# Second output projection: two groups of seven block products per pair instead of one

## What was changed

Pairs 3 and 4 (`TWO`) get a second group of seven, A, B, C, V1 to V4, over row tiles 4 to 7. It leads: A, V1 start the banks, and a, v1 add to them, so that the corrections are done once for both groups, after the second product of each kind. The pieces L2, L3, R2, R3 fall away. The weights of the second group have two buffers of their own, `extra`, in the place of `hboth`; its row sums are `m2shi`, `m2slo`, made in `branch` 2. Transposes, their parts and the squares of `xres` are given other places in the order. The core of the diff:

```diff
+TWO = (3, 4)
+SECOND = {"A": "a", "B": "b", "C": "c", "V1": "v1", "V2": "v2", "V3": "v3", "V4": "v4"}
...
+def entry_two(kind, n, ops, p):
+    order = []
+    for op, own in zip(ops, ("A", "a", "V1", "v1")):
+        order += [(kind, n, op), ("pair", p, own)]
+    return order + [("pair", p, op) for op in ("V2", "v2", "B", "b", "V3", "v3", "C", "c", "V4", "v4")]
+
+def leading(p, op):
+    return op.upper() if p in TWO else op
...
 def plain(p, side, first=2, last=8):
-    return [("pair", p, (side, n)) for n in range(first, last)]
+    return [("pair", p, (side, n)) for n in range(4 if p in TWO else first, last)]
...
-FLAT += entry("branch", 3, (4, 5, 6, 7), 3) + plain(3, "L") + plain(3, "R", 2, 4)
-FLAT += entry("pair", 3, LAST_OF_R, 4) + plain(4, "L") + plain(4, "R")
+FLAT += entry_two("branch", 3, (4, 5, 6, 7), 3) + plain(3, "L")
+FLAT += entry_two("pair", 3, LAST_OF_R, 4) + plain(4, "L") + plain(4, "R")
...
+def loads_of(kind, n):
+    if kind != "pair":
+        return range(4)
+    return [load for load in PAIR_LOADS if load[1] != 1] if n in TWO else PAIR_LOADS
+
+RING = [(kind, n, what) for kind, n in LOAD_ORDER for what in loads_of(kind, n)]
...
+def slot_free(kind, n, what):
+    return unit_done(*RING[RING_AT[kind, n, what] - 4])
...
-               ("pair", 3, ("L", 3)): G_MERGED + 6, ("pair", 4, ("L", 3)): G_H2, ("pair", 4, ("L", 6)): G_H2 + 2,
+               ("pair", 3, ("L", 5)): G_MERGED + 6, ("pair", 4, ("L", 4)): G_H2, ("pair", 4, ("L", 6)): G_H2 + 2,
...
-              ("pair", 2, ("L", 6)): G_MERGED, ("pair", 2, ("R", 3)): G_MERGED + 2, ("branch", 3, 4): G_MERGED + 4,
-              ("pair", 3, ("L", 6)): G_MERGED + 6, ("pair", 4, ("L", 6)): G_H2, ("pair", 4, ("R", 3)): G_H2 + 2,
+              ("pair", 2, ("L", 6)): G_MERGED, ("pair", 2, ("R", 3)): G_MERGED + 2, ("pair", 3, "a"): G_MERGED + 4,
+              ("pair", 3, ("L", 6)): G_MERGED + 6, ("pair", 4, ("L", 6)): G_H2, ("pair", 4, ("R", 4)): G_H2 + 2,
...
+        extra = [place(f"extra{k}", [P, 4, CW], at=o_h + 16384 * k) for k in range(2)]
...
+            def extra_load(p, w, c0, k):
+                src = w[CW:2 * CW, c0 + k * CW:c0 + (k + 1) * CW]
+                if p == 3:
+                    sp.wait_ge(m2_ready, 1)
+                else:
+                    sp.wait_ge(lo_ready, done_of("pair", p - 1, ("V4", "C")[k]))
+                sp.dma_start(extra[k][:], src.rearrange("(k p) n -> p k n", p=P)).then_inc(extra_in[k], 16)
...
-            for p in range(2):
-                pair_loads(3 + p, t["w_out_2"][0], 2 * p * CW)
+            for k in range(2):
+                extra_load(3, wo2, 0, k)
+            for side, r in loads_of("pair", 3)[:-1]:
+                pair_load(3, wo2, 0, side, r)
+            for k in range(2):
+                extra_load(4, wo2, 2 * CW, k)
+            pair_load(3, wo2, 0, *loads_of("pair", 3)[-1])
+            pair_loads(4, wo2, 2 * CW)
...
-                if (kind, n, op) == ("pair", 4, ("R", 2)):
+                if (kind, n, op) == ("pair", 4, "v4"):
                     h2_squares(0)
-                if (kind, n, op) == ("pair", 4, ("R", 5)):
+                if (kind, n, op) == ("pair", 4, ("L", 5)):
                     h2_squares(1)
...
+                    if op == "A":
+                        second_sum("V1", n)
+                        second_sum("V3", n)
+                    if op == "A" and n == 4:
+                        h2_add(0)
                     if op == "v1":
-                        pair_sum("v2", PAIR_TURN[n], n)
+                        pair_sum("v2", n)
+                    if op == "V1":
+                        second_sum("V2", n)
                     if op == "v2":
-                        pair_sum("v4", PAIR_TURN[n], n)
-                    if op == "v3":
+                        pair_sum("v4", n)
+                    if op == "V2":
+                        second_sum("V4", n)
+                    if op == leading(n, "v3"):
                         without_u2(n)
...
-                    if op == "c" and n == 4:
+                    if op == ("B" if n in TWO else "c") and n == 4:
                         h2_add(1)
-                    if op == "v4":
+                    if op == leading(n, "v4"):
                         without_u3(n)
...
+                    if n == 2 and op == 4:
+                        sums_of_rows(m2rows, mhi, mlo, m2raw, 4).then_inc(m2_raw, 1)
...
+                    if n == 3 and op == 0:
+                        dve.wait_ge(m2_hi, 1)
+                        dve.wait_ge(m_ready, 1)
+                        nc.vector.tensor_tensor(m2slo[:], m2raw[:], m2shi[:].bitcast(F32), ALU.subtract).then_inc(m2_ready, 1)
```

More of the change, by code:

```diff
@@ L143, with flat_home, flat_in, unit_done @@
               ("pair", 4))
+def loads_of(kind, n):
[3 more added lines that the diff above has]
+RING = [(kind, n, what) for kind, n in LOAD_ORDER for what in loads_of(kind, n)]
+RING_AT = {key: k for k, key in enumerate(RING)}
+FEWER = 2 * len(TWO) // 4
+assert len(RING) % 4 == 0
+def flat_home(kind, n, op):
+    if kind != "pair":
+        return op // 2, op % 2
+    if op in SECOND:
+        return ("extra",) + flat_home(kind, n, SECOND[op])
+    if op in ("a", "v1", "v2", "v4"):
+        return ("L", 0), 0
+    if op == "b":
+        return ("L", 0), 1
+    if op == "v3":
+        return ("R", 0), 0
+    if op == "c":
+        return ("R", 0), 1
+    return (op[0], op[1] // 2), op[1] % 2
+def flat_in(kind, n, what):
+    k = RING_AT[kind, n, what]
+    return k % 4, 16 * (Q_MIX - 2 + k // 4)
 def done_of(kind, n, op):
     return PLACE[kind, n, op] + 1
[L150 to L164, removed]
+def unit_done(kind, n, what):
+    if kind == "gate" and what < 2:
+        return first_of(Q_MIX - 3) + 2 * what + 2
+    return max(done_of(*key) for key in FLAT if key[:2] == (kind, n) and flat_home(*key)[0] == what)
+def slot_free(kind, n, what):
+    return unit_done(*RING[RING_AT[kind, n, what] - 4])
 ORDER = (("a", 0), ("b", 0), ("g", 0), ("c", 0), ("v1", 0), ("g", 1), ("v2", 0), ("u", 0), ("v3", 0),
@@ L463, in pair_raw, with flat_raw, pair_blocks @@
             return raw[:, m % 4, 2 * half:2 * half + 2, :]
+        def flat_raw(kind, n, op):
+            home = flat_home(kind, n, op)
+            if home[0] == "extra":
+                (side, _), half = home[1:]
+                return extra["LR".index(side)][:, 2 * half:2 * half + 2, :]
+            what, half = home
+            return raw[:, flat_in(kind, n, what)[0], 2 * half:2 * half + 2, :]
+        def pair_blocks(p, second):
+            if second:
+                return [extra[k][:, 2 * half:2 * half + 2, :] for k in range(2) for half in range(2)]
+            return [flat_raw("pair", p, op) for op in ("a", "b", "v3", "c")]
         def raw_piece(u, half):
@@ L2019, in _ @@
                 flat_hi(kind, n, op)
-                if kind == "pair" and op == "v4":
+                if kind == "pair" and op == ("C" if n in TWO else "v4"):
                     seed_right(n)
@@ L2030, in _ @@
                     nc.scalar.activation(hshi[:], hraw[:], ACT.Copy).then_inc(hs_hi, 1)
-                if before[1] == ("pair", "v1"):
+                if before[0] is not None and before[1] == ("pair", leading(before[0], "v1")):
                     seed_left(before[0])
-                if before[1] == ("pair", "v2"):
+                if before[1] == ("pair", "v2") and before[0] not in TWO:
                     keep_q5(before[0])
+                if kind == "pair" and op == "b" and n in TWO:
+                    keep_q5(n)
                 before = [n, (kind, op)]
@@ L2670, in flat_lo, with pair_sum @@
                 dve.wait_ge(hi_ready, g + 1)
-                source = pair_raw(op) if kind == "pair" else raw[:, op // 2, 2 * (op % 2):2 * (op % 2) + 2, :]
-                nc.vector.tensor_tensor(wlo[:, g % 4], source, whi[:, g % 4].bitcast(F32), ALU.subtract).then_inc(lo_ready, 1)
-            def pair_sum(kind, when, p):
-                b11, b21, b12, b22 = (raw[:, m, 2 * half:2 * half + 2, :] for m in range(2) for half in range(2))
+                nc.vector.tensor_tensor(wlo[:, g % 4], flat_raw(kind, n, op), whi[:, g % 4].bitcast(F32), ALU.subtract).then_inc(lo_ready, 1)
+            def pair_sum(kind, p):
+                b11, b21, b12, b22 = pair_blocks(p, False)
                 if kind == "v1":
-                    dve.wait_ge(raw_in[1], 16 * (when + 1))
+                    u, count = flat_in("pair", p, ("R", 0))
+                    dve.wait_ge(raw_in[u], count)
                     nc.vector.tensor_tensor(b11, b11, b12, ALU.add).then_inc(pair_sums, 1)
```

114 lines of the change are left out of this document (70 added, 44 removed).

## The program it belongs to

```python
merged = gate_a * (y_a @ w_branch_a[l]) + gate_b * (y_b @ w_branch_b[l])
x = x + merged @ w_out[l]
x = x + swiglu(rms_norm(x, norm_ffn[l]), w_gate_up[l], w_down[l])
```

## The kernel as it stood

| | |
|---|---|
| median of 3 runs | 1717.52 us (1717.45 to 1719.33) |
| the profiled execution | 1718.7 us, its span 1716.9 us |
| TensorE busy | 1705.0 us, 99% |
| VectorE busy | 1316.3 us, 77% |
| ScalarE busy | 985.2 us, 57% |
| mean DMA rate | 203 GB/s |

### One profiled run, no edit

The page is one execution under the profiler, slowest core; times in us unless marked ns, Lnnn a source line. Parts: engine busy times, 40 slices in busy tenths (PEclk is TensorE's granted clock), DMA queues, the critical chain, the costliest instruction groups (busy, mean ns, idle before and its releaser), DMA issues.

```text
span 1716.9 us, 23063 instructions
## 1 busy us (share of the span) xinstructions
PE 1705.0 (99%) x8599; PEld 1431.5 (83%) x8599; DVE 1316.3 (77%) x1615; ACT 985.2 (57%) x1381; POOL 167.1 (10%) x183
## 2 busy tenths in 40 slices
PE   9999999999999999999999999999999999999998
PEld 9999778888788887888888888788888888888887
DVE  6555775478666667775758767999999999999997
ACT  6335566556553445554545566566666666676663
POOL 1004373000000014000000000011001001001100
PEclk9999999999999999999999999999999999999999
DMA  9654434445686545456564565688688779769871
GB/s 323 231 170 146 138 133 132 138 164 187 201 265 192 171 145 160 163 170 221 172 218 153 194 213 200 207 255 264 239 247 256 245 208 283 249 204 279 250 259 67
DMA packets 200003, 348.18 MB, mean 203 GB/s; under 512 B 6896, under 2 KB 59760, under 8 KB 199408
## 3 DMA queue, kind: packets, MB, share of 16 engines
q1 hardware_dynamic: 187328, 324.21, 56.2%
q0 software_dynamic: 9792, 18.88, 6.0%
q10 hardware_dynamic: 2800, 3.96, 0.7%
HBM read 321.34 MB, written 2.10 MB: 188 GB/s over the span
## 4 chain that ended last, share of the span: by engine, by line
PE 90%; DVE 5%; issue 1%; POOL 1%; ACT 1%; DMA 1%; POOLq 0%; DVEq 0%; ACTq 0%
PE acc L787 6%; PE acc L789 6%; PE acc L788 6%; PE acc L1118 5%; PE acc L1119 5%; PE acc L1120 5%; PE acc L843 5%; PE acc L1340 4%; PE acc L1342 4%; PE acc L1341 4%; PE acc L1356 4%; PE acc L1354 4%; PE acc L1355 4%; PE acc L844 3%; PE acc L831 2%; PE acc L832 2%
## 5 line engine op out<-in xcount | busy, mean ns | idle before, releaser
L2101 ACT ACTIVATE whi<-raw 128x1024 fp32r<-128x1024 f32 x330 | 341.7, 1057 | 153.9 <-PE acc L1342 57.9
L2803 DVE TENSOR_TENSOR wlo<-raw,whi 128x1024 fp32r<-128x1024 f32 x330 | 393.4, 1223 | 33.8 <-ACT whi L2101 32.4
L2186 DVE TENSOR_TENSOR wlo<-raw,whi 128x1024 fp32r<-128x1024 f32 x193 | 241.1, 1252 | 185.4 <-ACT whi L1639 184.8
L1639 ACT ACTIVATE whi<-raw 128x1024 fp32r<-128x1024 f32 x193 | 203.2, 1057 | 123.6 <-PE acc L832 51.9
L2672 DVE TENSOR_TENSOR wlo<-raw,whi 128x1024 fp32r<-128x1024 f32 x131 | 159.0, 1223 | 80.7 <-ACT whi L1990 80.4
L1990 ACT ACTIVATE whi<-raw 128x1024 fp32r<-128x1024 f32 x131 | 137.8, 1060 | 123.0 <-PE acc L1120 66.5
L843 PE MATMUL acc<-hboth,whi 128*128 128x512 f32 x384 | 135.8, 398 | 0.0
L1354 PE MATMUL acc<-whi,fhi 128*128 128x512 f32 x320 | 124.7, 390 | 0.1
L1356 PE MATMUL acc<-whi,flo 128*128 128x512 f32 x320 | 124.5, 389 | 0.0
L1355 PE MATMUL acc<-wlo,fhi 128*128 128x512 f32 x320 | 124.5, 389 | 0.0
L844 PE MATMUL acc<-hboth,wlo 128*128 128x256 f32 x384 | 106.8, 278 | 0.0
(11 more groups left out here) (476 smaller groups left out, 4082.8 us busy)
## 6 DMA issues: line engine op xcount, KB each, us to landing
raw<-w_in SPq DMA_DIRECT2D x112, 1024.0 KB, 5.3
raw<-w_gate_up SPq DMA_DIRECT2D x88, 1024.0 KB, 7.4
raw<-w_down SPq DMA_DIRECT2D x44, 1024.0 KB, 5.2
raw<-w_out SPq DMA_DIRECT2D x32, 1024.0 KB, 5.3
xres<-down POOLq DMA_DIRECT2D x36, 512.0 KB, 9.6
raw<-w_branch_a SPq DMA_DIRECT2D x8, 1024.0 KB, 5.2
raw<-w_branch_b SPq DMA_DIRECT2D x8, 1024.0 KB, 5.1
fcopy<-fprod SPq DMA_DIRECT2D x9, 512.0 KB, 8.9
```

What stands on the lines that cost most here:

```text
L1639: nc.scalar.activation(whi[:, g % 4], raw[:, j // 2, 2 * (j % 2):2 * (j % 2) + 2, :], ACT.Copy).then_inc(hi_ready, 1)
L2101: nc.scalar.activation(ring(x, odd)[0], raw_piece(u, half), ACT.Copy).then_inc(hi_ready, 1)
L2186: nc.vector.tensor_tensor(wlo[:, g % 4], raw[:, j // 2, 2 * (j % 2):2 * (j % 2) + 2, :], whi[:, g % 4].bitcast(F32), ALU.subtract).then_in ...
L2803: nc.vector.tensor_tensor(lo, raw_piece(UNIT[what, r], half), hi.bitcast(F32), ALU.subtract).then_inc(lo_ready, 1)
```

## On the chip

About level: a run takes 0.17% more time than it did.

| | the kernel before | the change |
|---|---|---|
| median of 22 runs | 1717.34 us (1716.99 to 1719.33) | 1720.03 us (1719.04 to 1721.86) |
| the profiled execution | 1718.7 us | 1719.23 us |
| ratio of the times | | 1.0017, 95% interval 1.0011 to 1.0023 |

The change is 2.7 us or 0.17% slower. The interval leaves out 1, so the loss is real, though it is under the 0.2% that the prediction set as the least difference to be told. The forecast was 1718.7, 1.2 us above the median shown, in a range of 1715.0 to 1721.8. The two profiled executions lie only 0.5 us apart, since the one of before lost 1.6 us early in the program: the row sums that start at 888.34 start at 886.76 in the change. So times in the prediction are 1.6 us later than those of the rows here, and stretches are compared between landmarks.

What follows compares the result with a forecast made beforehand. TensorE, busy without a gap, bounds the kernel, provided VectorE keeps up. -2.7 us for 12 matmuls, +1.0 and +2.9 for waits in the two entries sum to +1.2, so a median of 1718.7 us, range 1715.0 to 1721.8.

Steps and rivals of the forecast that it cites:

- 12 matmuls, -2.7: TensorE in pairs 3 and 4: four whole pieces become seven products in each, 12 matmuls fewer, -2.7 us.
- First entry: Pair 3 among the last pieces of branch 3: TensorE waits for VectorE 0.6 us at b, 0.4 at V3, sum 1.0.
- Second entry: Pair 4 among R4 to R7 of pair 3: TensorE waits at R6, B, b and V3, sum 2.9 us.
- B, b and V3: Second entry: VectorE without a gap from R6's low part on makes TensorE wait 0.45, 0.9 and 0.35 us.
- R6: Second entry: this piece of pair 3 starts 1.2 us late, its low part queued behind sums v1 and v3.
- R0 at 970: Pair 4's load of R0, sixth of a cluster, lands at 970 us, and the sum v1 waits for it.
- Row sums 0: The second set of row sums on VectorE, ahead of the entries, has 4 us of cover and costs 0.
- squares 0: The moved squares on ScalarE, behind the high part of v4, leave 0.9 us of cover at L4 and cost 0.
- transposes without a wait: Transposes moved before L5 in pair 3 are ready for L6 with 0.9 us cover; failing costs 1 us, chance 0.05.
- Rival 2: Second entry: the cluster's loads share the engines, R4's lands later, waits total 6.0 us, time 1721.8; chance 0.12.
- Rival 1: Both entries: low parts come early enough, R0 lands by 968, nearly all 2.7 us is kept, 1714.8; chance 0.2.
- 0.13 for slower: Whole kernel: chance 0.13 that the change is slower by over 0.2%, above 1721.0 us.

Runs made afterwards that it cites:

- e1: The change with the 16 weight sums of pairs 3 and 4 cut to 32 of 1024 columns, results wrong; 1715.44 us, ratio 0.9989 to the kernel before.
- e3: The change with the weight sums cut to 32 columns and pair 4's two extra loads to a quarter, results wrong; 1715.87 us, ratio 0.9992 to the kernel before.
- e5: The change with the norm parts of the merged rows moved from behind a to behind v4 in pair 3; 1719.6 us, ratio 1.0011 to the kernel before.
- e4: The change with pair 4's two extra loads issued on SP ahead of pair 3's ring load of R4 and R5; 1717.46 us, ratio 1.0001 to the kernel before.
- e6: The change with the squares of xres put back behind R4 and R5 of pair 4; 1719.83 us, ratio 1.0014 to the kernel before.
- e9: The change with e4's order of loads, e5's place of the norm parts and pair 4's second addition behind v3; 1717.68 us, ratio 1.0003 to the kernel before.

## Afterwards

### Why the prediction was right, and where it was off

- *12 matmuls, -2.7*: right; `e1` and `e3` show just that once nothing waits.
- *First entry, 1.0 (b 0.6, V3 0.4)*: measured 0.61 and 0.34, restarts included (0.11 each, for which the sum has no term; without them the five smaller waits come out about 0.1 under the forecast, so that the close match is in part luck). `e5` shows that the two norm parts in VectorE's queue make b's.
- *Second entry, 2.9*: measured 3.2. B, b and V3 were forecast at 0.45, 0.9 and 0.35 and took 0.44, 0.88 and 0.33. R6 was forecast at 1.2 and took 1.53, 0.11 of it the restart. The mechanism was as put: R0's load last, the sums v1 and v3 and a low part behind it. The forecast put R0 at 970, which is 968.4 on the scale of these rows; v1 started at 968.86. `e4` shows that the place of the extra loads on SP decides it.
- *Row sums 0, squares 0, transposes without a wait*: right; the row sums run as counted (886.76 to 889.61, where the next operation starts), TensorE has no wait at L6, and `e6` shows it for the squares.
- *Rival 2, loads that share the engines*: TensorE doesn't wait at R4 or A. *Rival 1*, the lag absorbed, needed VectorE to have slack, which `e1` gives it and the change doesn't.
- *The step that was missing*: the sum ended with the entries and took the time behind them as fixed. 0.8 to 1.3 us came there, in the loop (0.5 to 1.3 up to the end). The entries' sum, +1.2, measured +1.4 by the waits and +1.6 by the landmarks; the rest of the 2.7 is this. The chances came from the entries alone, so 0.13 for slower was somewhat low for a ratio that came out at 1.0017. The forecast for the median was 1.3 us under what was measured; that the range still held is owed to its width, since nothing in it was meant for a loss behind the entries.

The term that decides whether the scheme pays is VectorE's: 12 matmuls save 2.7 us, and the weight sums of the second group with the low parts keep VectorE at 19.64 of 20 us, where a run of products gives it 1.36 for each and it needs 1.135 for every operation.

### What to carry to other kernels

Count a scheme that trades products for sums on the engine that makes the sums, operation by operation from the last point where it had slack, with the time from one start to the next (1.135, not 1.22): here that gave five of six waits to 0.06 us. Then look at what was set behind what on the load queue: two loads issued 4 and 2 us ahead of a cluster gave back 2.5 us. A queue that is full moves its waits on when one operation is taken away (`e5`, `e9`); only less work on it ends them (`e1`).

### What the runs showed of the hardware

- A wait of TensorE costs more than its bracket: the matmul after the one that waited starts 0.30 to 0.34 behind it, not 0.2267, and gaps of 0.22 to 0.26 have no bracket at the matmul, only at its weight load (0.51 and 0.49 for the two V3 in the change). PE's rows of waits told 2.4 of 4.1 us.
- Six loads of 1 MB issued within 9 us took up to 13.8 us to land, against a median of 5.3, while the DMA engines moved 403 GB/s.
- One program fetch of 0.01 MB (q14) among loads that fill the DMA engines went with a load that landed 0.6 us later (10.4 against 9.8) and with 0.5 us of TensorE's time in the first body of the loop, 150 us behind the edit and in code that it didn't touch; padding VectorE's program moved the fetch, and the 0.5 us went. Fetches among the same loads of the second and fourth bodies went with no loss, so that the fetch is the cause is argued, not shown.
